# The output of an RWKV-7 head pair computed turned from centred values, its normalisation moved into the next step of a decoder trunk's kernel

### What does this kernel compute?

```python
def step(state, inp):                       # over the 256 tokens
    rt, wt, kt, vt, kkt, at = inp
    sa = jnp.einsum('bhvk,bhk->bhv', state, -kkt)
    state = state * wt[:, :, None, :] + sa[..., None] * (kkt * at)[:, :, None, :] + vt[..., None] * kt[:, :, None, :]
    return state, jnp.einsum('bhvk,bhk->bhv', state, rt)
...
mean = jnp.mean(y, axis=-1, keepdims=True)
var = jnp.mean(jnp.square(y - mean), axis=-1, keepdims=True)
yn = ((y - mean) * lax.rsqrt(var + RW_GN_EPS)).reshape(B, S, RW_WIDTH) * ln_w + ln_b
bonus = (jnp.sum(r_h * k_h * r_k, axis=-1, keepdims=True) * v_h).reshape(B, S, RW_WIDTH)
return ((yn + bonus) * g).astype(p.dtype)
```

### What was edited?

The values are turned by a product with a centring matrix in place of a transpose, so `y` comes out centred. It is made as [value, token]: values and solved values become the stationary side (128x64), and the two heads' results go to the two halves of the partitions. The squares are taken by ACT straight from the accumulator, `yT` is its copy, and no transposes follow. The variance comes from a product with the matrix of ones per head, which is set into the next step, as are root, scaling (on POOL), affine part and gate copy. The gate and bonus products move ahead of the second half of `y`. In step 7 its own output is finished within the step. The diff stands here engine by engine, cut to its core (renumbered slices of small tables, the semaphores' names and an unused gain are left out). First the constant, then PE:

```diff
+    c[:, C_CENTRE:C_CENTRE + P] = np.eye(P) - (s // 64 == t // 64) / 64.0
...
+            def output_variance(j):
+
+                pe.wait_ge(S["rw_ysq"], j + 1)
+                pe.matmul(bank(3)[:, 0:T], head_ones, ysq, start=True, stop=True).then_inc(S["rw_yvar"], 1)
...
-                    last = transposed(bank(4)[:, 256 + c * P:256 + (c + 1) * P], xm[:, 2, c * P:(c + 1) * P])
+                    last = pe.matmul(bank(4)[:, 256 + c * P:256 + (c + 1) * P], xm[:, 2, c * P:(c + 1) * P],
+                                     cst[:, C_CENTRE:C_CENTRE + P], start=True, stop=True)
                 last.then_inc(S["rw_vt"], 1)
+                if j > 0:
+                    pe.wait_ge(S["rw_yT"], j)
...
+                if j > 0:
+                    output_variance(j - 1)
                 dense(22)
...
                 waits(pe, j + 1, "rw_kt", "rw_ssmax")
+                if j > 0:
+                    pe.wait_ge(S["rw_yrs"], 2 * j - 1)
...
-                for h in range(2):
-                    o, v = bank(2)[:, 256 + 64 * h:320 + 64 * h], slice(64 * h, 64 * h + 64)
-                    pe.matmul(o, KTR[:, 2 * h, P:2 * P], Vn[:, 0, v], start=True, stop=False)
-                    pe.matmul(o, LTR[:, 2 * h, P:2 * P], Us[:, 0, v], start=False, stop=True)
+                for moving, still in ((KTR, Vn), (LTR, Us)):
+                    for h in range(2):
+                        pe.matmul(bank(2)[HALVES[h], 256:384], still[:, 0, HALVES[h]], moving[:, 2 * h, P:2 * P],
+                                  start=still is Vn, stop=still is Us)
                 dense(2)
...
                 last.then_inc(S["rw_U1"], 1)
-                dense(2)
-                pe.wait_ge(S["rw_Us1"], j + 1)
-                pe.matmul(bank(2)[:, 384:512], AR[:, 1, 1], S0, start=True, stop=False, skip_group_check=True)
-                for h in range(2):
-                    o, v = bank(2)[:, 384 + 64 * h:448 + 64 * h], slice(64 * h, 64 * h + 64)
-                    pe.matmul(o, KTR[:, 2 * h + 1, P:2 * P], Vn[:, 1, v], start=False, stop=False, skip_group_check=True)
-                    last = pe.matmul(o, LTR[:, 2 * h + 1, P:2 * P], Us[:, 1, v], start=False, stop=True, skip_group_check=True)
-                last.then_inc(S["rw_y"], 1)
-
                 pe.wait_ge(S["rw_late"], 32 * j + 32)
                 pe.matmul(bank(1)[:, 0:T], gu, sgl, start=True, stop=True).then_inc(S["rw_g"], 1)
                 pe.wait_ge(S["rw_suml"], 2 * j + 2)
                 pe.matmul(bank(0)[:, 0:T], head_r, parts[:, 0], start=True, stop=False)
                 pe.matmul(bank(0)[:, 0:T], head_r, parts[:, 1], start=False, stop=True).then_inc(S["rw_bonus"], 1)
+                dense(2)
+                pe.wait_ge(S["rw_Us1"], j + 1)
+                pe.matmul(bank(2)[:, 384:512], S0, AR[:, 1, 1], start=True, stop=False, skip_group_check=True)
+                for moving, still in ((KTR, Vn), (LTR, Us)):
+                    for h in range(2):
+                        last = pe.matmul(bank(2)[HALVES[h], 384:512], still[:, 1, HALVES[h]], moving[:, 2 * h + 1, P:2 * P],
+                                         start=False, stop=still is Us, skip_group_check=True)
+                last.then_inc(S["rw_y"], 1)
+                if not more:
+                    dense(4)
+                    output_variance(j)
                 dense(KT * 6 - done[0])
-                pe.wait_ge(S["rw_yn"], j + 1)
-                for c in range(2):
-
-                    last = transposed(bank(1)[:, 256 + c * P:256 + (c + 1) * P], flat(yc)[:, c * P:(c + 1) * P])
-                last.then_inc(S["rw_yT"], 1)
```

ACT:

```diff
+            def output_root(j):
+
+                act.wait_ge(S["rw_yvar"], j + 1)
+                act.activation(yrs, bank(3)[:, 0:T], ACT.Ln, bias=c_gn).then_inc(S["rw_yrs"], 1)
+                act.wait_ge(S["rw_yrs"], 2 * j + 1)
+                act.activation(yrs, yrs, ACT.Exp, scale=-0.5).then_inc(S["rw_yrs"], 1)
+
+            def output_scaled(j):
+
+                act.wait_ge(S["rw_yn"], j + 1)
+                act.wait_ge(S["rw_late"], 32 * j + 32)
+                act.activation(yT, yT, ACT.Identity, scale=pln[:, 0:1], bias=pln[:, 1:2]).then_inc(S["rw_yTs"], 1)
+
+            def gate_copied(j):
+
+                act.wait_ge(S["rw_g"], j + 1)
+                act.activation(gT, bank(1)[:, 0:T], ACT.Copy).then_inc(S["rw_gs"], 1)
...
                 act.activation(ag, bank(0)[:, 0:T], ACT.Sigmoid, bias=pj[:, P_A0:P_A0 + 1]).then_inc(S["rw_a"], 1)
+                if j > 0:
+                    gate_copied(j - 1)
                 if j == 0:
                     high(2)
                 act.preload_act_table_set("natural_log_exp_and_others")
-                if not more:
-                    output_rounded(j - 1)
...
                 act.activation(atmp, rn, ACT.Square).then_inc(S["rw_rn"], 1)
                 if j > 0:
+                    output_root(j - 1)
+                if not more:
+                    output_scaled(j - 1)
                     late_loads(j)
+                    output_rounded(j - 1)
                 high(3)
...
                 high(7)
+                if j > 0 and more:
+                    output_scaled(j - 1)
+                    late_loads(j)
...
+                act.wait_ge(S["rw_y"], j + 1)
+                act.activation(ysq, bank(2)[:, 256:512], ACT.Square, scale=1.0 / 8).then_inc(S["rw_ysq"], 1)
+                act.wait_ge(S["rw_end"], j + 1)
+                act.activation(yT, bank(2)[:, 256:512], ACT.Copy).then_inc(S["rw_yT"], 1)
                 if more:
                     key_squares(j + 1)
...
-                act.preload_act_table_set("sigmoid_and_others")
                 high(14)
...
+                if more:
+                    act.preload_act_table_set("sigmoid_and_others")
...
+            output_root(NRW - 1)
+            output_scaled(NRW - 1)
+            gate_copied(NRW - 1)
```

POOL and DVE:

```diff
+            def output_normed(j):
+
+                pool.wait_ge(S["rw_yT"], j + 1)
+                pool.wait_ge(S["rw_yrs"], 2 * j + 2)
+                pool.tensor_tensor(yT, yT, yrs, ALU.mult).then_inc(S["rw_yn"], 1)
...
                 if not more:
+                    output_normed(j - 1)
                     output(j - 1)
                 turn(j, 1)
+                if more and j > 0:
+                    output_normed(j - 1)
...
-                dve.reduce_sum(ymean, y4, AX.X).then_inc(S["rw_ymean"], 1)
...
-                dve.tensor_scalar(ymean, ymean, 1.0 / 64, None, ALU.mult).then_inc(S["rw_ymean"], 1)
...
-                dve.tensor_tensor(yc, y4, ymean.unsqueeze(2).broadcast_to([P, 4, 64]), ALU.subtract).then_inc(S["rw_yc"], 1)
...
-                dve.reduce_sum(yvar, ysq, AX.X).then_inc(S["rw_yvar"], 1)
...
-                dve.tensor_tensor(yc, yc, yrs.unsqueeze(2).broadcast_to([P, 4, 64]), ALU.mult).then_inc(S["rw_yn"], 1)
+                if not more:
+                    dve.wait_ge(S["rw_yT"], j + 1)
+                    dve.wait_ge(S["rw_yrs"], 2 * j + 2)
+                    dve.tensor_tensor(yT, yT, yrs, ALU.mult).then_inc(S["rw_yn"], 1)
                 evacuate(4)
```

More of the change, by code:

```diff
@@ L41 @@
 C_QUART = C_IDQ + 32
-C_END = C_QUART + P
+C_CENTRE = C_QUART + P
+C_END = C_CENTRE + P
 P_MU, P_W0, P_A0, P_KK, P_KA, P_RK = 0, 3, 4, 5, 6, 7
 NPAR = 8
[L47 to L50, removed]
+G_ATT0, G_FFN0, G_ATT1, G_FFN1 = 0, 16, 32, 48
+G_LB0, G_LB1 = 64, 80
+G_SUB, G_HGN, G_MUW, G_MUG = 96, 97, 98, 99
+G_LAM = 100
 NG = G_LAM + 256
@@ L109, in build @@
         gn = sb("gains_sb", [P, NG])
-        small = sb("small", [P, 96])
+        small = sb("small", [P, 88])
         x = sb("x_residual", [P, KT, T])[:]
@@ L161, in build @@
         S0 = take(P)
-        yc = take(4, 64)
-        ysq = take(4, 64)
+        yrs = take(T)
+        ysq = take(T)
         rn = take(T)
@@ L243, in build @@
         scl = small[:, 18:19]
-        ymean = small[:, 20:24]
-        yvar = small[:, 24:28]
-        yrs = small[:, 32:36]
         amx = small[:, 36:40]
@@ L251, in build @@
         aln = small[:, 54:56]
-        ars = small[:, 56:58]
+        ars = small[:, 32:34]
         nrt = small[:, 28:30]
         upper = small[:, 48:52]
-        lower = small[:, 92:96]
-        hlb = small[:, 60:76]
-        homl = small[:, 76:92]
+        lower = small[:, 20:24]
+        hlb = small[:, 56:72]
+        homl = small[:, 72:88]
         acc = [ctx.enter_context(nc.psum_tensor(f"acc{i}", [P, 512], F32)) for i in range(2)]
@@ L851, in even_step @@
                 act.activation(Us[:, 1], bank(2)[:, 0:P], ACT.Copy).then_inc(S["rw_Us1"], 1)
+                act.wait_ge(S["rw_y"], j + 1)
+                act.activation(ysq, bank(2)[:, 256:512], ACT.Square, scale=1.0 / 8).then_inc(S["rw_ysq"], 1)
+                act.wait_ge(S["rw_end"], j + 1)
+                act.activation(yT, bank(2)[:, 256:512], ACT.Copy).then_inc(S["rw_yT"], 1)
                 if more:
                     key_squares(j + 1)
-                act.wait_ge(S["rw_yc"], j + 1)
```

(16 more changed lines are left out.)

11 lines of the change are left out of this document (2 added, 9 removed).

### Where does the old version spend its time?

The page is one execution under the profiler, slowest core; times in us unless marked ns, Lnnn a source line. Parts: engine busy times, 40 slices in busy tenths (PEclk is TensorE's granted clock), DMA queues, the critical chain, the costliest instruction groups (busy, mean ns, idle before and its releaser), DMA issues.

```text
span 2483.6 us, 45860 instructions
## 1 busy us (share of the span) xinstructions
PE 2466.9 (99%) x16576; PEld 2161.3 (87%) x16576; DVE 1830.0 (74%) x3028; ACT 1237.7 (50%) x1798; POOL 504.0 (20%) x436
## 2 busy tenths in 40 slices
PE   9999999999999999999999999999999999999998
PEld 8888888888888888888888888888888888888887
DVE  7888888766665666567989999997666556655665
ACT  5666666544433444344655656555444434443444
POOL 0123322222200221022212322213222012200220
PEclk9999999999999999999999999999999999999999
DMA  7333333455555555554554444445455555555553
GB/s 274 121 138 139 121 121 121 170 186 186 194 194 187 186 186 190 192 192 170 189 184 169 169 165 172 153 163 215 178 188 187 202 186 186 186 203 185 187 195 127
DMA packets 65570, 438.32 MB, mean 176 GB/s; under 512 B 9408, under 2 KB 10816, under 8 KB 15808
## 3 DMA queue, kind: packets, MB, share of 16 engines
q1 hardware_dynamic: 61632, 436.29, 49.4%
q10 hardware_dynamic: 3840, 0.70, 0.1%
HBM read 434.87 MB, written 2.10 MB: 176 GB/s over the span
## 4 chain that ended last, share of the span: by engine, by line
PE 85%; DVE 8%; issue 4%; ACT 2%; DMA 1%; ACTq 0%; SPq 0%; DVEq 0%
PE acc L333 29%; PE acc L403 17%; PE mixer_banks L414 10%; PE acc L385 9%; PE acc L397 9%; PE acc L368 6%; DVE w_low L323 2%; DVE arena L1568 2%; DVE arena L446 1%; DVE arena L1556 1%; PE mixer_banks L1695 1%; PE acc L330 1%; DVE arena L1558 1%; DMA w_raw<-w_even 1%; PE mixer_banks L1783 0%
## 5 line engine op out<-in xcount | busy, mean ns | idle before, releaser
L318 ACT ACTIVATE w_high<-w_raw 128x1024 fp32r<-128x1024 f32 x831 | 863.3, 1057 | 892.5 <-PE acc L385 387.5
L323 DVE TENSOR_TENSOR w_low<-w_raw,w_high 128x1024 fp32r<-128x1024 f32 x832 | 1048.9, 1287 | 123.0 <-ACT w_high L318 121.7
L333 PE MATMUL acc<-h_split,w_high 128*128 128x512 f32 x3184 | 818.5, 396 | 1.0
L333 PEld LDWEIGHTS acc<-h_split,w_high 128*128 128x128 f32 x3184 | 575.3, 188 | 110.2 <-DVE arena L446 3.1
L565 POOL TENSOR_TENSOR arena<-arena,norm_scale 128x256 f32<-128x256 f32 x152 | 238.5, 1569 | 1340.9 <-DVE arena L446 1321.2
L446 DVE TENSOR_REDUCE arena<-acc 128x256 f32<-128x512 f32 x285 | 196.2, 688 | 289.3 <-PE acc L403 178.2
L403 PE MATMUL acc<-h_split,w_high 128*128 128x512 f32 x1376 | 328.2, 391 | 0.0
L403 PEld LDWEIGHTS acc<-h_split,w_high 128*128 128x128 f32 x1376 | 252.9, 188 | 48.9
L368 PEld LDWEIGHTS acc<-h_split,w_low 128*128 128x128 f32 x1824 | 263.7, 190 | 27.4
L368 PE MATMUL acc<-h_split,w_low 128*128 128x256 f32 x1824 | 273.4, 282 | 0.0
L333 PE MATMUL acc<-mix_split,w_high 128*128 128x512 f32 x752 | 185.7, 393 | 0.6 <-DVE x_residual L1140 0.6
(11 more groups left out here) (335 smaller groups left out, 2297.0 us busy)
## 6 DMA issues: line engine op xcount, KB each, us to landing
w_raw<-w_gu SPq DMA_DIRECT2D x176, 1024.0 KB, 4.8
w_raw<-w_odd SPq DMA_DIRECT2D x64, 1024.0 KB, 4.8
w_raw<-w_even SPq DMA_DIRECT2D x49, 1024.0 KB, 4.9
w_raw<-w_last SPq DMA_DIRECT2D x44, 1024.0 KB, 4.8
w_raw<-w_down SPq DMA_DIRECT2D x32, 1024.0 KB, 4.9
w_raw<-w_down SPq DMA_DIRECT2D x16, 768.0 KB, 4.3
w_raw<-w_odd_out SPq DMA_DIRECT2D x12, 1024.0 KB, 4.8
w_raw<-w_even_out SPq DMA_DIRECT2D x10, 1024.0 KB, 4.8
```

What stands on the lines that cost most here:

```text
L318: act.activation(wh[:, self.res, ks], raw[:, self.raw, ks], ACT.Copy).then_inc(high_done, 1)
L323: dve.tensor_tensor(wl[:, self.res, ks], raw[:, self.raw, ks], wh[:, self.res, ks].bitcast(F32), ALU.subtract).then_inc(low_done, 1)
L333: pe.matmul(acc[self.acc][:, 0:2 * T], wh[:, self.res, k], flat(both), start=k == 0, stop=stop)
```

### What were the times without the change?

| | us |
|---|---|
| median of 3 runs | 2486.32 |
| lowest and highest run | 2485.87, 2486.61 |
| profiled execution, its own time | 2485.35 |
| its span, first to last instruction | 2483.6 |
| PE busy | 2466.9 (99%) |
| DVE busy | 1830.0 (74%) |
| ACT busy | 1237.7 (50%) |
| POOL busy | 504.0 (20%) |
| even steps, from the first line 1739 to the end of step 7's tiles | 59.13 to 459.48 |

### Did it help?

About level: a run takes 0.31% more time than it did.

The changed kernel takes 2493.91 us (median of 8 runs, 2493.03 to 2494.42); the kernel before, run beside it, 2486.16. The ratio is 1.0031, 95% interval 1.0022 to 1.0041: slower by 7.75 us, above the 5 us that a measurement of this kernel can tell. The profiled execution's span is 2491.8 us against 2483.6, so it shows 8.2 us. Where they lie is read step by step.

A forecast was written before the change was run, and what follows sets the result against it. PE, busy in every microsecond of a step, was taken as the bound; 0.0 for steps 0 to 6, +3.5, +0.65 and -0.18 in step 7 sum to +4.0, giving a 2490.3 us median, range 2486.0 to 2494.5 (forecast's own 2488.5 to 2492.3).

The forecast's parts named there:

- the likeliest class: Whole kernel: a measured change within 0.2% (5 us, 2481.3 to 2491.3), given chance 0.55.
- the +4.0 of the sum: Whole kernel: 0.0 for steps 0 to 6, +3.5 and +0.65 in step 7, less 0.18 for y's first half.
- PE's account: PE's time per step: transposes -0.22, values +0.21, variance +0.43, halves of y -0.36, together +0.06 us.
- the first rival: Start of step 7: the clock falls while PE stands, costing 1.3 us or twice that, 2491.6 to 2493; chance 0.27.
- What bounds the kernel: Every step: PE is busy throughout (49.59 us in step 6), so work taken off VectorE or ScalarE gives nothing by itself.
- the 0.72 for a half: Products of each half of y: paired passes 0.44, entering 0.09, leaving 0.09, first tile 0.10 late; 0.90 before.
- What moves at no cost in steps 1 to 6: Steps 1 to 6: moved ScalarE, POOL and VectorE work and small loads stay off PE's path, adding no wait.
- The chain in step 7: Start of step 7: root, scaling, affine part, bonus, gate, rounding of step 6's output hold tile 13 until 10.9 us.
- the +3.5 for the start of step 7: PE's wait for tile 13 delays line 1757 from 10.2 to 13.7 us; bounds 3.0 to 4.9.
- The cover in step 7: POOL's second turn ends 2 us before PE needs it; ScalarE's splitting comes 4 us later, but so do its readers.
- The end of step 7: Before `ahead`: block 4's later residual makes PE wait 1.1 us instead of 0.26, costing +0.65, bounds 0.2 to 1.2.
- the two terms: Late in step 7: +0.65 for block 4's later residual, and 0.18 given back by the first half of y.

The follow-up runs named there:

- e14: Changed kernel with the two products for the state put between the first half's pairs, so three visits to half-array tiles a step: 2496.17 us, steps of 50.15.
- e11: Changed kernel with both halves' products of y together and the full-array product with the state last, one visit a step: 2491.16 us, steps of 49.47.
- e10: e9 with the variance's product in one pass instead of four, squares and ones in reduced form: 2486.41 us, steps of 49.52.
- e2: Changed kernel with 20 added products, read by nobody, before the wait for tile 13 in step 7: 2491.32 us.
- e3: Kernel before the change, with ScalarE in step 7 rounding step 6's output behind two weight-splitting pairs, some 4 us later: 2490.91 us.
- e1: Changed kernel with tile 13 of the first output block in step 7 multiplied behind the score products: 2493.04 us.
- e8: e1 with, in step 7, GpSimd's second turn ahead of the moved scaling and ScalarE's values copy ahead of the moved root: 2489.20 us.
- e12: e8 with ScalarE's first two splitting pairs in step 7 put into its two waits for GpSimd: 2489.51 us.
- e9: e8 with both halves' products together as in e7, and block 4 evacuated in step 7 ahead of the last output's scaling: 2489.20 us.
- e13: All mends together: e12, e11's order, e9's early evacuation of block 4 and e10's one-pass variance: 2483.31 us, steps of 49.15.
- e4: Changed kernel with both halves' products of y in one place, the second half's sum altered, so only times are read: 2491.33 us, steps of 49.47.
- e7: Changed kernel with both halves' products in one place as in e4, but the first half's four in front, sums whole: 2493.87 us, steps of 49.83.

### Why was the prediction right or wrong?

It gave 2490.3, and 2486.0 to 2494.5; 2493.91 lies in that range and above the forecast's own, 2488.5 to 2492.3. The likeliest sign was right, the likeliest class (inside 0.2%) was not. Against the +4.0 of the sum the profiles show 8.25: 2.2 more at the start of step 7, 1.1 in PE's account, 0.3 at the end of step 7, 0.85 behind it, 0.12 less before step 0. The range held them because it was wide enough for the first rival; that the 0.85, which no term foresaw, still fitted in is luck.

- **What bounds the kernel.** Right: PE is busy through steps 1 to 6 as before, and e14, e11 and e10 show that what is added to or taken from PE's columns comes out of the step whole.
- **PE's account.** +0.06 a step was forecast, +0.22 measured. The mechanism held (the halves pair, changing over costs), and the mis-sized term is the 0.72 for a half: it measured 0.79. "Entering 0.09, leaving 0.09 and a first tile 0.10 late" were right, each within 0.01; what lacked was the second pair's late start, 0.05 (whether by its weights, no run shows apart). Two halves a step make 0.14 of the 0.16 that were off, and over steps 0 to 6 some 1 us. The variance was right at 0.43.
- **What moves at no cost in steps 1 to 6.** Right: none of it made a wait.
- **The chain in step 7.** Right by hops: released at 11.4, forecast 10.9; the scaling took 1.01 where 0.8 was taken, the bonus 0.87 for 0.7, the affine part 0.60 for 0.5. The pause is 4.84 us ("4 to 5"). One reading under it was wrong: in the trace GpSimd's 0.64 in the earlier trace rows was not "alone" but beside a scan of VectorE (line 1203, 408.59 to 410.17), and the 1.22 began beside a weight rest (line 323); a busy VectorE by itself does not set the length.
- **The step that failed** is the +3.5 for the start of step 7, whose sum has the pause and puts the clock behind it at nothing: it measured 5.7. Of the 2.2 missing, 1.8 are the clock, shown by e2; 0.4 the later release. It was the first rival, at a price inside its 1.3 to 2.6; e3 shows that the pause brings it about without the change. The prediction left it out of the sum and gave it half the chance of the forecast, since no row of before has PE standing for 4 us in mid-kernel. The Trainium skill, TensorE: Matmul & The Clock Gate, HAM oscillation, says just this of a long gap between bursts, and the trace agrees: 0.50 behind the pause.
- **The cover in step 7.** "2 us of cover" for the second turn and "so does all that reads them" for the splitting were right for this kernel, and only because PE itself stood: e1, e8 and e12 took the pause away, and the turn, the splitting and block 0 each became the next wait.
- **The end of step 7.** Right in the wait: 1.04 us (1.1 forecast). From line 1787 to `ahead` it is 0.77 us more than before, where the two terms gave 0.65 less 0.18.
- **Not forecast:** +0.9 us in the odd layer, whose code the change doesn't touch. From one of its sixteen heads to the next are 25.24 to 25.26 us or 25.34 to 25.37. Of the fourteen such distances in its loop 6 are long in the kernel before, 13 after, and 10 in e3, which is the kernel before with a pause (one profile of each). So the longer distance comes without the change too, and more often in e3 than in the kernel before; what sets which of the two a head takes stays open.

### What carries over to other kernels?

Work that is put off into the next iteration, where there is slack, is paid for in the last iteration, which has no next one. Follow there the hops between engines and, at each hop, what stands behind it in that engine's queue, since mending the first wait only uncovers the next queue. Where TensorE is the bound, count the changes between full and part-array tiles like work, and gather the part-array products into one visit. A pause of TensorE like these of 3.6 to 4.95 us costs its own length and then the slow clock behind it, so even products that nobody reads can pay (1.8 us in e2).

### What did the runs show that was not expected?

The clock's fall isn't settled by the pause alone when that is about 2 us. Windows of 1 us, 20 us into step 7, in e8 and then in e10, which both stood about 2.2 us at the same place just before:

```profile
427.17:428.17 1.00, 1.00 (x5) 0.91 (x4) 0.97 (x8) 0.08 (x1) 0.00 (x0) 0.50 1.15 131
```

```profile
425.26:426.26 1.00, 1.00 (x7) 0.90 (x6) 0.97 (x8) 0.07 (x1) 0.00 (x0) 1.00 1.02 131
```

PE works through the same products in both, at a granted clock of 0.50 in the one and 1.00 in the other. e9 (a wait of 2.2 us) and e13 (1.88) have it at 0.50 as well, e12 (1.87, the same place as e13's) and the kernel before (1.87) at 1.00, while the pauses of 3.6 to 4.95 us in e1, e3, the kernel after and the four made from it with its pause (e4, e7, e11, e14) each brought 0.50. In those seven the fall comes while PE still stands; in e8, e9 and e13 it comes 1.0 to 1.6 us after PE has started again. What decides it behind a pause of about 2 us stays open.

A fall costs some 1.5 us at that place: the products that ScalarE negates into `nR` start at t = 36.73 in e9 and 35.19 in e10, at 36.97 in e13 and 35.46 in e12. So single profiles that differ by that much tell nothing of an edit there, and the 0.95 us that e12 seems to gain on e8 in the table's last column is no more than this. A median can mix executions with and without a fall; that the medians of e8 and e9 agree, while their profiles, both with a fall, differ by 1.2 us, may come of it, which no run shows.
